# Attention scores on one Trainium2 core: two query parts stacked on 128 rows, two products in place of three

**Profile.** One profiled execution on the slowest core, in us unless ns is written; L12 is line 12 of the kernel. 1 busy time (PEld: TensorE's weight loads), 2 busy tenths in 40 slices (PEclk: granted clock), 3 DMA queues, 4 the chain that ended last, 5 costly groups with the idle time before them and its releaser, 6 DMA issues.

```text
span 1286.4 us, 17186 instructions
## 1 busy us (share of the span) xinstructions
PE 1271.8 (99%) x6843; PEld 1117.2 (87%) x6843; DVE 731.1 (57%) x1238; ACT 506.5 (39%) x950; POOL 102.8 (8%) x148
## 2 busy tenths in 40 slices
PE   8999999999999999999999999999999999999997
PEld 7999989999999998888888888888888888888886
DVE  6488842222222226646976666666554466886976
ACT  7355634111111133534543333333334334344653
POOL 4002682000000000100000000000000000000110
PEclk9999999999999999999999999999999999999999
DMA  8211011111101116422142424242477743234552
GB/s 274 92 34 34 18 34 39 38 45 49 50 33 50 50 33 196 147 91 74 58 180 101 170 99 171 98 173 100 169 266 259 241 119 82 82 115 144 167 180 107
DMA packets 42096, 143.50 MB, mean 112 GB/s; under 512 B 5250, under 2 KB 5330, under 8 KB 39946
## 3 DMA queue, kind: packets, MB, share of 16 engines
q1 hardware_dynamic: 37632, 127.48, 29.0%
q0 software_dynamic: 4240, 14.66, 3.8%
q10 hardware_dynamic: 146, 0.27, 0.1%
HBM read 103.74 MB, written 39.75 MB: 112 GB/s over the span
## 4 chain that ended last, share of the span: by engine, by line
PE 94%; DVE 3%; ACT 2%; issue 1%; DMA 0%; DVEq 0%; ACTq 0%
PE ps L1733 11%; PE ps L1734 11%; PE ps L1735 11%; PE ps L2214 8%; PE ps L2213 8%; PE ps L2215 8%; PE ps L2088 7%; PE ps L2090 7%; PE ps L2089 7%; PE ps L1983 7%; PE ps L2070 2%; PE ps L1754 2%; PE ps L2222 1%; PE ps L2221 1%; DVE pr L1267 1%
## 5 line engine op out<-in xcount | busy, mean ns | idle before, releaser
L1733 PE MATMUL ps<-xn,wr 128*128 128x384 f32 (+2 forms) x624 | 209.5, 336 | 0.0
L1734 PE MATMUL ps<-xn,wr 128*128 128x384 f32 (+2 forms) x624 | 207.1, 332 | 0.0
L1735 PE MATMUL ps<-xn,wr 128*128 128x384 f32 (+2 forms) x624 | 207.0, 332 | 0.0
L2214 PE MATMUL ps<-op 128*128 128x512 f32 x448 | 176.1, 393 | 0.0
L2215 PE MATMUL ps<-op 128*128 128x512 f32 x448 | 175.4, 392 | 0.0
L2213 PE MATMUL ps<-op 128*128 128x512 f32 x448 | 175.4, 391 | 0.0
L1556 DVE TENSOR_TENSOR op<-opf,op 128x512 fp32r<-128x512 f32 x112 | 81.1, 724 | 103.1 <-ACT op L1047 103.0
L1040 ACT ACTIVATE op<-opf 128x512 fp32r<-128x512 f32 x112 | 70.7, 631 | 165.9 <-DMA opf<-hidden_operands 165.9
L1145 DVE TENSOR_TENSOR wr<-raw,wr 128x1024 fp32r<-128x1024 f32 x36 | 44.5, 1236 | 139.3 <-ACT wr L710 139.2
L1733 PEld LDWEIGHTS ps<-xn,wr 128*128 128x128 f32 x624 | 118.3, 190 | 1.7
L1734 PEld LDWEIGHTS ps<-xn,wr 128*128 128x128 f32 x624 | 118.3, 190 | 1.3
(11 more groups left out here) (342 smaller groups left out, 2510.9 us busy)
## 6 DMA issues: line engine op xcount, KB each, us to landing
raw<-in_weights SPq DMA_DIRECT2D x74, 512.0 KB, 3.7
hidden_operands<-fo SPq DMA_DIRECT2D x16, 1792.0 KB, 5.9
opf<-hidden_operands SPq DMA_DIRECT2D x112, 256.0 KB, 2.7
wb<-in_weights SPq DMA_DIRECT2D x32, 512.0 KB, 4.7
xrow<-in_x_prompt SPq DMA_DIRECT2D x8, 512.0 KB, 8.4
xr<-in_x_prompt POOLq DMA_DIRECT2D x8, 512.0 KB, 5.5
residual_rows<-h POOLq DMA_DIRECT2D x8, 512.0 KB, 3.0
hb<-residual_rows SPq DMA_DIRECT2D x8, 512.0 KB, 3.6
```

What stands on the lines that cost most here:

```text
L1733: pe.matmul(out, wh, rh, start=(i == 0), stop=False)
L1734: pe.matmul(out, wh, rl, start=False, stop=False)
L1735: mm = pe.matmul(out, wl, rh, start=False, stop=(i == last))
L2214: pe.matmul(out, x[:, 0, rows_], x[:, 3, :], start=False, stop=False)
```

**Old kernel.**

- median of 3 runs: 1288.1 us (1286.96 to 1290.12)
- profiled execution, its time: 1288.15 us
- profiled execution, its span: 1286.4 us
- TensorE matmul, busy: 1271.8 us, 99% of the span
- VectorE, busy: 731.1 us, 57%
- ScalarE, busy: 506.5 us, 39%
- mean granted TensorE clock: 0.997 of full speed
- chain of work that ended last: TensorE 94%, VectorE 3%, ScalarE 2%, issue 1%

**Task.**

```python
def window_attention(q, k, v, valid, bias, sinks):
    s = jnp.einsum('bnqkgd,bnskd->bnkgqs', q, k,
                   preferred_element_type=jnp.float32) * (HEAD_DIM ** -0.5) + bias
    s = jnp.where(valid[None, :, None, None], s, NEG_INF)
    sink = sinks.astype(jnp.float32).reshape(1, 1, N_KV_HEADS, GROUP, 1, 1)
    m = jnp.maximum(jnp.max(s, axis=-1, keepdims=True), sink)
    p = jnp.exp(s - m)
    denom = jnp.sum(p, axis=-1, keepdims=True) + jnp.exp(sink - m)
    p = (p / denom).astype(v.dtype)
    return jnp.einsum('bnkgqs,bnskd->bnqkgd', p, v)

# in reference(), for the prompt
q, k, v, up, ga, gp = project_in(hp, norm_pre_mix[l], w_in[l], b_in[l])
o = window_attention(q, band(k), band(v), valid_p, bias_p, attn_sinks[l])
```

**Modification.** The queries' tile `qo` had, for both key heads together, the leading part in one plane and the remainder in another. It now has a plane for each key head, in which the head's own half of the partitions holds the leading part and the other half the remainder. The keys' leading part `kk` likewise has a plane for each key head, with the same 64 rows in both halves; the keys' remainder goes to a new tile `kl`. A score tile is then one product over all 128 partitions (leading and remainder of the queries by the leading keys) and one over the head's 64 partitions (leading queries by the keys' remainder). The evictions that write these tiles are done by halves: two instructions on ScalarE for a query group and four for a key group, where there was one, and two on VectorE where there was one.

```diff
-        kk = at("kk", [P, 2, ROWS], R32, f32r)
+        kk = at("kk", [P, KVH, ROWS], R32, f32r)
+        kl = at("kl", [P, SEQ], R16 + 12544, f32r)
...
+        def lane_of(g):
+            return slice(g * HD, (g + 1) * HD)
...
     # ScalarE, in_group
-                    dst = kk[:, 0, cs(c)] if n == U_K else qo[:, 0, n - U_Q, cs(c)]
-                    act.activation(dst, src, ACT.Identity, bias=b).then_inc(in_hi, 1)
+                    for g in range(KVH):
+                        own, other = lane_of(g), lane_of(1 - g)
+                        dst = kk[:, g, cs(c)] if n == U_K else qo[:, g, n - U_Q, cs(c)]
+                        if n == U_K:
+                            act.activation(dst[other], src[own], ACT.Identity, bias=b[own])
+                        one = act.activation(dst[own], src[own], ACT.Identity, bias=b[own])
+                    one.then_inc(in_hi, 1)
...
     # VectorE, in_group
-                dve.scalar_tensor_tensor(out=dst[:, 1, cs(c)], in0=src, scalar=b, in1=dst[:, 0, cs(c)].bitcast(f32),
-                                         op0=ALU.add, op1=ALU.subtract).then_inc(freed["D"], 1)
+                for g in range(KVH):
+                    own, other = lane_of(g), lane_of(1 - g)
+                    if n == U_K:
+                        cols = slice(CH[c][0], min(CH[c][0] + w, SEQ))
+                        low, high = kl[own, cols], kk[own, g, cols]
+                    else:
+                        low, high = qo[other, g, n - U_Q, cs(c)], qo[own, g, n - U_Q, cs(c)]
+                    m = low.shape[1]
+                    one = dve.scalar_tensor_tensor(out=low, in0=src[own, 0:m], scalar=b[own], in1=high.bitcast(f32),
+                                                   op0=ALU.add, op1=ALU.subtract)
+                one.then_inc(freed["D"], 1)
...
     # TensorE, score_products
                     for x in (0, 2, 1, 3):
                         g, b, (k0, kw) = x // 2, 2 * (u % 4) + x % 2, keys(u, x)
-                        lane = slice(g * HD, (g + 1) * HD)
                         first = (b + 1) * P - kw
-                        q_ = [qo[lane, part, u // 4, b * P:(b + 1) * P] for part in range(2)]
-                        k_ = [backwards(kk[lane, part, :], first, kw) for part in range(2)]
+                        both = qo[:, g, u // 4, b * P:(b + 1) * P]
                         out = scores(x)[:, k0:k0 + kw]
-                        pe.matmul(out, q_[0], k_[0], start=True, stop=False)
-                        pe.matmul(out, q_[0], k_[1], start=False, stop=False)
-                        mm = pe.matmul(out, q_[1], k_[0], start=False, stop=True)
+                        pe.matmul(out, both, backwards(kk[:, g, :], first, kw), start=True, stop=False)
+                        mm = pe.matmul(out, both[lane_of(g)], backwards(kl[lane_of(g), :], first, kw), start=False, stop=True)
```

More of the change, by code:

```diff
@@ L1191, in in_group @@
                 src = ps[:, bank_of(g), 0:w]
-                dst = kk if n == U_K else qo[:, :, n - U_Q, :]
                 if c == NC_ - 1:
```

**After the run.** New time over old: 1.0189, so slower.

With the change the kernel took 1312.95 us (median of 4 runs, 1311.43 to 1314.09) against 1287.53 us before on the same chip: 1.0189 times as long, 95% interval 1.0177 to 1.0202. It is 25 us slower; the forecast was 1300 us, 1290 to 1309.

What follows compares the result with a forecast made beforehand. The prediction took TensorE to set the pace in the score stage. It summed 1288.1 + 3.7 + 9.6 + 1 = about 1302 us, shaded to 1300 as some changes may be cheaper, range 1290 to 1309.

Steps and rivals of the forecast that it cites:

- no gain from fewer products: Score stage: 64 fewer products in all save TensorE no time; slower given 0.75, faster 0.07.
- two passes more: Score units on TensorE: eight passes in place of six, 0.23 us more per unit, at most 3.7 us over 16 units.
- the price of a change: Score units on TensorE: six more changes between full and half rows, about 0.1 us each, times 16 units, some 9.6 us.
- The 0.17 us of idle: Start of an old score unit on TensorE: 0.17 us of issue before the first load, noted beside the row-size changes.
- the evictions: Queries and keys: VectorE's evictions, 0.6 us each, added in nine score steps, lengthen TensorE's waits by about 1 us.

**Why the prediction was wrong in size.**

**The main cause.** The new order goes 128 rows, 64 rows, 128 rows, 64 rows, and TensorE pays 0.2 us for each change of row size, eight times in each of 16 score units. Products of one size start 0.117 us apart, whether all over 128 rows or all over 64; in the changed kernel they start 0.315 us apart. With this pattern of products put alone into the kernel before, its evictions untouched, the kernel took 1309.25 us, 21.2 of the 25 us; with the same number of products all over 128 rows it took 1290.1 us. The Trainium skill, "TensorEngine Tiling (Array Packing)", Key Properties, says that changing the tiling mode drains TensorE; the trace agrees in that no weight load runs ahead of its product across such a change, and gives the price that the page does not, 0.315 - 0.117 = 0.198 us.

**Right: no gain from fewer products.** The prediction said that twelve 64-row products had run in pairs, six passes a unit, and that eight unpairable ones would cost two passes more. With two full products a tile and nothing else changed the kernel was 2.0 us slower (1.0022, 1.0012 to 1.0031), inside the at most 3.7 us it was given; part of the two passes came back at the unit's end, where the transposes now follow 0.12 us behind the last product in place of 0.22. Where the three old products were all put on one half of the array, so that none paired, the stage went from 94.3 to 103.8 us: the pairing was real.

**Wrong by half: the price of a change, the step that failed.** The prediction priced a change at about 0.1 us, from the kernel before: 0.22 us after a unit's first product and 0.22 us before the transpose that ends it, each 0.1 us over the pitch. That made a term of 9.6 us; it measured about 19, 1309.25 us with the sizes alternating less 1290.1 us with one size. A change costs twice, and each of those edges showed only one of its two parts. The next weight load waits until the old product is nearly through: in the changed kernel a 64-row product recorded from 175.12 us for 0.38 us is followed at 175.43, and before the change one recorded from 157.87 for 0.29 us at 158.09, both 0.07 us before the recorded end. Then the product whose load could not run ahead is itself 0.1 us longer (0.38 for 0.28 us), which delays its successor. The profile models the ends of products, but the starts show both parts: in the changed kernel with its products sorted by size, the one change from 128 to 64 rows inside a unit has 0.21 us ahead of the first 64-row product and 0.22 us behind it (starts at 156.17, 156.38 and 156.60 us), where the pitch is 0.117. At a unit's start the first part lay ahead of the first product, inside the 0.17 us of issue; at its end the second part fell on the transposes. In a row of changes every product pays both. The 0.17 us of idle had been noted and then left out of the price.

With 0.2 us the same sum is 3.7 + 6 x 0.2 x 16 + 1 = 24 us, 1312 us, and 1312.95 us was measured. That it lands so near is partly luck. A unit grew by 1.61 us (0.91 to 2.52), which is two passes of 0.117 and seven edges of 0.197 us, not six: its start, counted as a change of rows in the old kernel alone, costs as much in the new one, though the products with the values ahead of it use 128 rows too. Against that seventh edge, the narrower tiles of some units and 0.6 us of waits that went away shorten the stage.

**Wrong, but hidden: the evictions.** The prediction gave them about 1 us. Alone in the kernel before they cost 11.0 us (1298.93 us): a half eviction takes VectorE as long as a whole one, 0.61 us, and ScalarE's second one comes before it, so the softmax of a unit falls behind TensorE's 6.5 us step. In the changed kernel the step is 8.1 us, long enough for them: the score stage takes 116.09 us with the doubled evictions, TensorE busy in all of it, and 116.09 us without. There they can show only outside the stage. It begins 3.8 us later in the changed kernel's trace than in that of the products alone (64.91 and 61.11 us), but 2.3 us of this are there before the first key is evicted: the last eight of the first 24 projection products begin at 18.08 and at 15.77 us, because TensorE ran its first products at the slower pitch (0.32 us for 384 columns) for longer. The kernel before did so too (17.75 us, its stage at 62.88), so this is not the change's doing. About 1.5 us are left for the evictions, near the 1 us forecast. The rest of the 4 us between 25.4 and 21.2 is open, and the two intervals overlap (1.0177 to 1.0202 and 1.0158 to 1.0194).

Because the evictions hold up a short step and not a long one, mending the products alone recovered only half: with the changed kernel's products sorted by size (1300.77 us) or all made full (1300.38 us), the evictions became the limit, at a stage of 104 us.

**What to carry to other kernels.**

Before merging products, look at how many ran side by side: two 64-row products on different halves of the array cost one pass, so three for each of two heads are three passes, and a stacked full product plus a 64-row one for each head are four. Keep products of one row size together, or make them all full, since a change costs more than a whole pass of 256 columns. When two changes each lengthen another engine's step, their costs need not add (21.2 and 11.0 us alone, 25 together): take away the larger and the smaller comes out from behind it.

**What was not expected of the hardware.**

A change of row size takes 0.198 us each way, 1.7 times the 0.117 us of the product it delays. An edge of that kind also stands where no row size changes: in the kernel with every score product over 128 rows, the start behind a unit's first product comes after 0.23 us in place of 0.12. The products with the values ahead of it have weights of 64 columns in place of 128; no run changes that alone.

TensorE's clock fell around two short waits. In the kernel with the evictions alone it waited 1.58 us for VectorE at 74.64 us, and 1.14 us again before 76.77 us; the granted clock was 0.67 on average over the unit, 1.00 in the same unit before the change. Here are the window from the unit's first score product to the next unit's, and rows of the timeline of the projection group in it.

```profile
74.64:85.09 10.45, 9.31 (x53) 8.69 (x53) 7.51 (x32) 6.68 (x23) 0.00 (x0) 0.67 0.01 2
```
```profile
78.00 0.52 PE L1744 MATMUL ps<-xn,wr 128*128 128x384 f32 x1
78.32 0.52 PE L1745 MATMUL ps<-xn,wr 128*128 128x384 f32 x1
...
82.97 0.34 PE L1745 MATMUL ps<-xn,wr 128*128 128x384 f32 x1
83.15 0.34 PE L1743 MATMUL ps<-xn,wr 128*128 128x384 f32 x1
```

The window row gives microseconds, then busy time of TensorE, its loads, VectorE, ScalarE and GpSimd, the granted clock, and the DMA share and GB/s. Products of 384 columns start 0.32 us apart at the lower level (1.2 GHz) and 0.174 us at the upper (2.4 GHz). Some 15 of them at 0.146 us extra are about 2.2 of this run's 11 us; in the same unit after the change there was no wait, and the clock stayed at 1.00. Waits of that length do not decide it alone: with the changed kernel's products all over 128 rows, TensorE waited 1.71 us at 75.97 us and 0.90 us before 78.09 us in that unit, and the clock stayed at 1.00; with them sorted by size it waited 1.55 and 0.94 us, and the clock was 0.67 on average.
